# First eight adaLN weight units of a two-layer trunk kernel: from VectorE sums to plain fp32 blocks on TensorE

## The chip, the cores and the metric

The kernel runs on one core of one Trainium2 chip. The metric is the device time of one execution in microseconds; of several runs the median counts. Before the change it is 1581.6 us, the median of 3 runs (1580.66 to 1581.83).

## What is computed

A trunk of two transformer layers on 256 tokens of width 1024, all in fp32. Each layer modulates its normalised input with six vectors of 1024 numbers (shift, scale and gate, for the mixer and for the feed-forward part) that come from one conditioning vector `c`:

```python
    c_act = jax.nn.silu(c)
    for layer in range(DEPTH):
        mod = c_act @ w_ada[layer] + b_ada[layer]
        shift_m, scale_m, gate_m, shift_f, scale_f, gate_f = [
            m[:, None, :] for m in jnp.split(mod, N_MOD, axis=-1)]
        h = rms_norm(x, g_mix[layer]) * (1.0 + scale_m) + shift_m
        mixed = token_mixer(h, ...)
        x = x + gate_m * mixed
        h = rms_norm(x, g_ffn[layer]) * (1.0 + scale_f) + shift_f
        ...
        x = x + gate_f * y
```

The mixer has latent attention and stick-breaking attention side by side; layer 0 has a dense SwiGLU, layer 1 one with 8 experts. `c_act @ w_ada[layer]` is a product of one row of 1024 with a matrix of 1024 x 6144. The change is about the first 2048 columns of it in layer 0, which are `shift_m` and `scale_m`: nothing of layer 0 can be multiplied before they are known.

## The kernel before, in words

Weights come from HBM as a stream of units of up to 1 MB (4 blocks of 128 rows by 512 columns, 128 x 2048 in SBUF) into the 7 slots of `raw`. SyncE issues the loads in the order of the list `stream`, in `load` (L352 issues); a load into a slot waits until the unit that was there has been used. Each unit has a use: "split" (ScalarE copies it into `w_hi`, `hi`, L467; VectorE subtracts to get `w_lo`, `lo`, L728; TensorE multiplies with three products, L1240 to L1242), "pe" (TensorE reads it in fp32 as it is, `plain_unit`, counted by `plain_used`) and "dve" (below, counted by `vec_used`). Before the change "pe" is the use of `w_uq` and `w_ukv` alone.

The ada units are pairs: chunk r of 512 columns has a half with rows 0 to 511 and one with rows 512 to 1023. In use "dve", `sum_unit` on VectorE multiplies each of the four 128-row blocks of a half with its column of `cols2` (the conditioning vector, 128 numbers to a column) and adds them up into `ring_sum` (or `ff_sum`): one operation on L797 for the first block of a chunk and seven on L799 for the others. After both halves the 128 partitions of the sum are still to be added, and TensorE does that with a vector of ones, in `across` (L1261: four fp32 matmuls with a 128 x 128 block of the sum as stationary operand and one moving column of ones; L1258 where a row is wanted). `crossed` counts these.

The stream begins with eight ada units, chunks 0 to 3 of layer 0. Each engine has its own order, written out by hand. At the start these are:

- SyncE: small rows, units 0 and 1, `x`, positions, units 2 to 6, and from unit 7 on each load behind the wait for its slot (unit 8 and 9 are the first two halves of `w_in`, 10 and 11 the next two, 12 an ada unit, 13 `w_in`, 14 ada, 15 `w_in`).
- VectorE: copy the two transposed constants to `cols1` and `cols2`; four `sum_unit`; `variance`, `normalise(0)` (writes `y`); four `sum_unit`; wait for `crossed` of 4; `mod_shift` (L762) and `mod_gain` (L768, L769) from bank 4; `lo(0)`; `split_operand` (L748, L750).
- TensorE: two transposes of constants; `across(0)`, `across(1)`; `transposes(0, 2)` (16 transposes of `y`, L1283); `across(2)`, `across(3)`; then the first product `rows_product(0, LAT, m)`.
- ScalarE: squares of `x` (L503), `hi(0)`, wait for `mod_done`, `evacuate` (L484, eight pieces of `hf` out of the banks with gain and shift), further `hi`.

At the start of layer 1 TensorE runs `across(12 + n, 2, 4 * n)` for n from 0 to 7 with nothing in between.

Of the kernel before, what the change touches and what calls it, by code (L numbers as in the profile page):

```python
# [16 lines left out]
P = 128  # L17
# [16 lines left out]
def trunk_kernel(nc, x_in, c_in, positions, w_ada, b_ada, g_mix, g_ffn, w_in, g_q_lat, w_uq, g_kv_lat,  # L34
                 w_ukv, g_grp_mla, g_grp_sb, w_out, w_ff_gate, w_ff_up, w_ff_down, w_router, b_router,
                 w_ex_gate, w_ex_up, w_ex_down, g_final, out):
    L, D, _ = w_ada.shape
    T = x_in.shape[1]
    G = T // P
    KD = D // P  # L40
# [16 lines left out]
    stream = []  # L57
# [5 lines left out]
    def k_rows(w, half, c0, n):  # L63

        return w[half * 512:(half + 1) * 512, c0:c0 + n].rearrange("(k p) n -> p k n", p=P)

    def add_ada(l, c, half):
        stream.append((k_rows(w_ada[l], half, c * 512, 512), 4, 512, "dve"))

    def add_cols(name, w, c0, n):  # L70
        for half in range(2):
# [29 lines left out]
    IN_FF = range(10, 20)  # L101
# [3 lines left out]
    ff_ada = {j: 1 for j in range(FF_FIRST, len(ff_order) - 1) if j % 4}  # L105
    ff_ada[FF_FIRST] = 2

    for u in ada_units[:8]:
        add_ada(*u)
    for l in range(L):  # L110

        ada = iter(ada_units[8:2 * IN_FF.start] if l == 0 else ada_units[2 * IN_FF.stop:])
# [61 lines left out]
    with ExitStack() as ctx:  # L174
# [540 lines left out]
        def _(dve):  # L715
# [55 lines left out]

            def gate_half(b, r, gate, half, bias, biases):

                dve.wait_ge(crossed, r + 1)
                dve.wait_ge(bias_in, 16 * biases)
                c = slice(half * 512, (half + 1) * 512)
                dve.tensor_tensor(gate[:, c], bias, bank[b][:, :], ALU.add).then_inc(gate_done, 1)  # L777

            vec = [0]

            def sum_unit():

                n = units_of["dve"][vec[0]]
                r, half = vec[0] // 2, vec[0] % 2
                vec[0] += 1
                w = unit_view(n)
                unit_wait(dve, n)
                if r not in IN_FF:
                    dst = ring_sum[:, r % 2, :]
                    if r >= 2 and half == 0:  # L790
                        dve.wait_ge(crossed, r - 1)
                else:
                    dst = ff_sum[:, r - IN_FF.start, :]
                for k in range(4):
                    ck = cols2[:, 4 * half + k:4 * half + k + 1]
                    if half == 0 and k == 0:
                        ins = dve.tensor_scalar(dst, w[:, k, :], ck, None, ALU.mult)  # L797
                    else:
                        ins = dve.scalar_tensor_tensor(out=dst, in0=w[:, k, :], scalar=ck, in1=dst, op0=ALU.mult, op1=ALU.add)  # L799
                    if k < 3:  # L800
                        link(ins)
                ins.then_inc(vec_used, 1)
                if half == 0:
                    dve.wait_ge(vec_used, vec[0])
# [41 lines left out]
            dve.tensor_copy(cols1[:, :], bank[0][:, 0:P]).then_inc(cols_done, 1)  # L846
            dve.tensor_copy(cols2[:, 0:30], bank[0][:, P:P + 30]).then_inc(cols_done, 1)
            dve.wait_ge(cols_done, 2)
            for _ in range(4):
                sum_unit()  # L850
            variance([(0, 2, D)])
            normalise(0)
            for _ in range(4):
                sum_unit()
            s = 0
            for l in range(L):
                m = ONE_LAYER * l
                RM = 4 if l == 0 else IN_FF.stop
                if l == 0:
                    dve.wait_ge(crossed, 4)  # L860
                    mod_shift(0, 0, 4, 0)
                    mod_gain(0, 0, 4, KD)
                    lo(s); s += 1
                    split_operand(m, hf)
                    lo(s); s += 1
                    lo(s); s += 1
                    rotation_angles()
                else:
                    variance([(0, 2, D)])
                    normalise(4 * l)  # L870

                    dve.wait_ge(crossed, IN_FF.stop)
                    for i in range(2):
                        mod_shift(1, i, 2, 2 * KD * i)
                        mod_gain(1, i, 2, 2 * KD * i + KD)
                    split_operand(m, hf)
                    lo(s); s += 1
# [62 lines left out]
                for i in range(6 + 2):  # L940
# [40 lines left out]
                    if i < 2 and l == 0:  # L981
                        sum_unit()
                    if i == 3 and l == 0:
                        dve.wait_ge(crossed, 8)
                        mod_shift(0, 1, 7, 0)
                    if 1 <= i <= 6:
                        j = i - 1
# [29 lines left out]
                for c in range(2):  # L1017
                    add_gated(gate_m, (ends["out", l, 0], ends["out", l, 1]), {0: 5 * l + 1, 2: 5 * l + 2},
                              lambda i: probs[:, i, :], (c,))
                    if (l, c) == (0, 0):  # L1020
                        dve.wait_ge(crossed, 10)
                        mod_gain(0, 1, 0, 0)
                if l == 1:
                    for half in range(2):
# [210 lines left out]
        def _(pe):  # L1235
# [16 lines left out]
            def across(r, b, c0=None):  # L1252


                pe.wait_ge(vec_used, 2 * r + 2)
                src = ff_sum[:, r - IN_FF.start, :] if r in IN_FF else ring_sum[:, r % 2, :]
                if c0 is None:
                    last = mm(bank[b][:, :], ones[:, :], src, start=True, stop=True)  # L1258
                else:
                    for j in range(4):  # L1260
                        last = mm(bank[b][:, c0 + j:c0 + j + 1], src[:, j * P:(j + 1) * P], ones[:, 0:1], start=True,  # L1261
                                  stop=True, skip_group_check=True)
                last.then_inc(crossed, 1)
# [65 lines left out]
            pe.transpose(bank[0][:, 0:P], rows1[:, :], ident[:, :])  # L1329
            pe.transpose(bank[0][:, P:P + 30], rows2[0:30, :], ident[0:30, 0:30]).then_inc(cols_tp, 1)  # L1330
            pe.wait_ge(cols_done, 2)
            across(0, 4, 0)
            across(1, 4, 4)
            transposes(0, 2)
            across(2, 4, 8)
            across(3, 4, 12)
            normed = 0
            for l in range(L):
                m = ONE_LAYER * l
# [346 lines left out]
```

## Time and profile before

| | |
|---|---|
| median of 3 runs | 1581.6 us (1580.66 to 1581.83) |
| span of the profiled execution | 1578.7 us |
| TensorE matmul busy | 1488.8 us (94%), 7418 recorded |
| VectorE busy | 1297.0 us (82%) |
| ScalarE busy | 952.1 us (60%) |
| moved by DMA | 466.58 MB, mean 296 GB/s |

The profile covers one execution. PE is TensorE's matmul records, PEld its weight loads, DVE VectorE, ACT ScalarE, SPq SyncE's queue. L12 is line 12 of the kernel. PEclk is the TensorE clock that was granted, as a share of 2.4 GHz: 1.00 is the upper level, 0.50 (1.2 GHz) the lower. One fp32 matmul with distinct operands is two records, since four matmuls of `across` give eight records on L1261; a transpose is one. TensorE's records overlap, so the pace of a stream is the difference of start times divided by the count, and not the duration of one.

### The profile page before, as it was taken

The numbers are of one execution on the slowest core, as the hardware profiler recorded it, in microseconds if no ns is written. First come the engines' busy times: TensorE is split into PE (matmuls) and PEld (weight loads), VectorE is DVE, ScalarE is ACT, GpSimd is POOL, SyncE is SP. The second block draws the span as 40 slices with busy tenths as digits, with TensorE's granted clock in tenths as the row PEclk, the third lists the DMA queues.
The fourth block names the chain that finished last, engine by engine and source line by source line (L and its number), as shares of the span: only waits on it lengthen the run. The fifth ranks groups of instructions, "written<-read, shape, count | busy, mean of one in ns | idle before, by whom it ended". The sixth has DMA issues, their size and how long they took to land.

```text
span 1578.7 us, 20138 instructions
## 1 busy us (share of the span) xinstructions
PE 1488.8 (94%) x7418; PEld 1224.5 (78%) x7418; DVE 1297.0 (82%) x1149; ACT 952.1 (60%) x889; POOL 5.0 (0%) x33
## 2 busy tenths in 40 slices
PE   2988899999997799999999999999999999999996
PEld 2867799998876587777878878878777787887885
DVE  6977888877677688888798798888888879879886
ACT  1645343334363577767677677677776767767764
POOL 0000000000000000000000000000000000000000
PEclk9998899998998899999999999999999999999998
DMA  9962599894613599999989989989999999998990
GB/s 336 328 240 81 174 338 324 310 323 141 219 49 119 192 359 367 323 338 360 338 318 366 348 319 363 356 299 357 366 329 333 365 337 315 380 334 323 361 363 31
DMA packets 203881, 466.58 MB, mean 296 GB/s; under 512 B 8734, under 2 KB 10940, under 8 KB 203836
## 3 DMA queue, kind: packets, MB, share of 16 engines
q1 hardware_dynamic: 203836, 465.98, 81.9%
q8 instruction: 29, 0.48, 0.1%
q14 instruction: 16, 0.13, 0.0%
HBM read 464.90 MB, written 1.05 MB: 295 GB/s over the span
## 4 chain that ended last, share of the span: by engine, by line
PE 88%; DVE 6%; ACT 4%; issue 2%; DMA 1%; SPq 0%; DVEq 0%; ACTq 0%
PE bank L1240 25%; PE bank L1242 25%; PE bank L1241 25%; PE bank L1562 2%; PE bank L1608 2%; ACT hgf L654 1%; DVE w_lo L1155 1%; DVE ring_sum L799 1%; ACT w_hi L666 1%; PE bank L1576 1%; PE bank L1283 1%; PE bank L1261 1%; PE bank L1440 1%; DMA raw<-in_w_ada 1%; PE bank L1418 1%
## 5 line engine op out<-in xcount | busy, mean ns | idle before, releaser
L1155 DVE TENSOR_TENSOR w_lo<-raw,w_hi 128x2048 fp32r<-128x2048 f32 x336 | 762.3, 2288 | 144.6 <-ACT w_hi L666 139.2
L666 ACT ACTIVATE w_hi<-raw 128x2048 fp32r<-128x2048 f32 x336 | 639.7, 1921 | 217.3 <-PE bank L1242 217.3
L1240 PE MATMUL bank<-w_hi,hg_hi 128*128 128x512 f32 x896 | 363.5, 406 | 7.0 <-DVE w_lo L1155 6.6
L1241 PE MATMUL bank<-w_lo,hg_hi 128*128 128x512 f32 x896 | 354.7, 396 | 0.0
L1242 PE MATMUL bank<-w_hi,hg_lo 128*128 128x512 f32 x896 | 354.7, 396 | 0.0
L1240 PEld LDWEIGHTS bank<-w_hi,hg_hi 128*128 128x128 f32 x896 | 168.7, 188 | 55.5 <-issue 10.0
L1242 PEld LDWEIGHTS bank<-w_hi,hg_lo 128*128 128x128 f32 x896 | 168.7, 188 | 40.9
L1241 PEld LDWEIGHTS bank<-w_lo,hg_hi 128*128 128x128 f32 x896 | 169.0, 189 | 36.2
L467 ACT ACTIVATE w_hi<-raw 128x2048 fp32r<-128x2048 f32 (+1 forms) x54 | 102.3, 1897 | 131.1 <-PE bank L1242 122.0
L1240 PE MATMUL bank<-w_hi,e_hi 128*128 128x512 f32 x448 | 177.9, 397 | 0.0
L1242 PE MATMUL bank<-w_hi,e_lo 128*128 128x512 f32 x448 | 177.2, 395 | 0.0
L1241 PE MATMUL bank<-w_lo,e_hi 128*128 128x512 f32 x448 | 177.1, 395 | 0.0
L728 DVE TENSOR_TENSOR w_lo<-raw,w_hi 128x2048 fp32r<-128x2048 f32 (+1 forms) x54 | 121.7, 2257 | 19.7 <-ACT w_hi L467 19.5
L1240 PE MATMUL bank<-h_hi,w_hi 128*128 128x256 f32 x448 | 128.2, 286 | 1.6 <-DVE gate_m L777 1.6
L1241 PE MATMUL bank<-h_lo,w_hi 128*128 128x256 f32 x448 | 126.8, 283 | 0.0
L1242 PE MATMUL bank<-h_hi,w_lo 128*128 128x256 f32 x448 | 126.7, 283 | 0.0
L1240 PEld LDWEIGHTS bank<-w_hi,e_hi 128*128 128x128 f32 x448 | 84.1, 188 | 24.9 <-DVE w_lo L1155 2.1
L1242 PEld LDWEIGHTS bank<-w_hi,e_lo 128*128 128x128 f32 x448 | 84.2, 188 | 20.3
L1241 PEld LDWEIGHTS bank<-w_lo,e_hi 128*128 128x128 f32 x448 | 84.3, 188 | 17.8
L1240 PEld LDWEIGHTS bank<-h_hi,w_hi 128*128 128x128 f32 x448 | 86.0, 192 | 4.2 <-DVE gate_m L777 3.2
L1241 PEld LDWEIGHTS bank<-h_lo,w_hi 128*128 128x128 f32 x448 | 86.1, 192 | 0.7 <-issue 0.5
L1242 PEld LDWEIGHTS bank<-h_hi,w_lo 128*128 128x128 f32 x448 | 86.0, 192 | 0.0
(245 smaller groups left out, 1527.5 us busy)
## 6 DMA issues: line engine op xcount, KB each, us to landing
raw<-in_w_ex_gate SPq DMA_DIRECT2D x112, 1024.0 KB, 6.2
raw<-in_w_ex_up SPq DMA_DIRECT2D x112, 1024.0 KB, 6.8
raw<-in_w_ex_down SPq DMA_DIRECT2D x112, 1024.0 KB, 6.5
raw<-in_w_ada SPq DMA_DIRECT2D x48, 1024.0 KB, 7.0
raw<-in_w_in SPq DMA_DIRECT2D x12, 1024.0 KB, 6.7
raw<-in_w_ff_gate SPq DMA_DIRECT2D x10, 1024.0 KB, 6.8
raw<-in_w_ff_up SPq DMA_DIRECT2D x10, 1024.0 KB, 6.6
raw<-in_w_ff_down SPq DMA_DIRECT2D x10, 1024.0 KB, 6.4
```

Of the source, the lines that this page charges most:

```text
L467: act_e.activation(w_hi[:, s % SPLIT, 0:words], raw[:, n % RAW, 0:words], ACT.Copy).then_inc(hi_done, 1)
L654: act_e.activation(hgf[:, k, :], bank[6 + k // 4][:, (k % 4) * P:(k % 4 + 1) * P], ACT.Identity, bias=mod[:, 1, 1, 0, k:k + 1], scale=mod[ ...
L666: act_e.activation(w_hi[:, (S0 + j) % SPLIT, :], raw[:, (N0 + j) % RAW, :], ACT.Copy).then_inc(hi_done, 1)
L728: dve.tensor_tensor(w_lo[:, s % SPLIT, 0:words], raw[:, n % RAW, 0:words], w_hi[:, s % SPLIT, 0:words].bitcast(F32), ALU.subtract).then_in ...
L799: ins = dve.scalar_tensor_tensor(out=dst, in0=w[:, k, :], scalar=ck, in1=dst, op0=ALU.mult, op1=ALU.add)
L1155: dve.tensor_tensor(w_lo[:, sl, :], raw[:, (N0 + j) % RAW, :], w_hi[:, sl, :].bitcast(F32), ALU.subtract).then_inc(lo_done, 1)
L1240: mm(o, lh, rh, start=first, stop=False, skip_group_check=True)
L1241: mm(o, lh, rl, start=False, stop=False, skip_group_check=True)
L1242: return mm(o, ll, rh, start=False, stop=last, skip_group_check=True)
L1261: last = mm(bank[b][:, c0 + j:c0 + j + 1], src[:, j * P:(j + 1) * P], ones[:, 0:1], start=True, stop=True, skip_group_check=True)
L1562: last = mm(bank[6 + k // 4][:, (k % 4) * P:(k % 4 + 1) * P], y[:, g, k * P:(k + 1) * P], sel[:, g, :], start=(k % 4 == 0 and g == 0), sto ...
L1608: last = pe.transpose(bank[2][:, a * P:(a + 1) * P], e_act[:, a * P:(a + 1) * P], ident[:, :])
```

## The change

The eight first ada units get use "pe". `sum_unit` no longer handles them: VectorE goes from the copies right to `variance` and `normalise(0)` and then waits for `plain_used` of 8 where it waited for `crossed` of 4. TensorE gets `ada_columns(r)`: for each of the two halves of chunk r it takes the unit as it lies in `raw`, and for each of 4 column blocks and 4 row blocks it does one fp32 matmul with the 128 x 128 weight block as stationary operand and one column of `cols2` as moving operand, accumulated over the 8 row blocks into column `4 * r + j` of bank 4. Chunks 0 to 2 come before `transposes(0, 2)`, chunk 3 after. All later chunks stay as they are; their semaphore counts are shifted by FIRST = 4.

```diff
-    def add_ada(l, c, half):
-        stream.append((k_rows(w_ada[l], half, c * 512, 512), 4, 512, "dve"))
+    def add_ada(l, c, half, use="dve"):
+        stream.append((k_rows(w_ada[l], half, c * 512, 512), 4, 512, use))
...
-    for u in ada_units[:8]:
-        add_ada(*u)
+    FIRST = 4
+    for u in ada_units[:2 * FIRST]:
+        add_ada(*u, use="pe")
...
             def sum_unit():
                 n = units_of["dve"][vec[0]]
-                r, half = vec[0] // 2, vec[0] % 2
+                r, half = vec[0] // 2 + FIRST, vec[0] % 2
...
-                    if r >= 2 and half == 0:
-                        dve.wait_ge(crossed, r - 1)
+                    if r >= FIRST + 2 and half == 0:
+                        dve.wait_ge(crossed, r - FIRST - 1)
...
             dve.wait_ge(cols_done, 2)
-            for _ in range(4):
-                sum_unit()
             variance([(0, 2, D)])
             normalise(0)
-            for _ in range(4):
-                sum_unit()
...
                 if l == 0:
-                    dve.wait_ge(crossed, 4)
+                    dve.wait_ge(plain_used, 2 * FIRST)
                     mod_shift(0, 0, 4, 0)
                     mod_gain(0, 0, 4, KD)
...
             def across(r, b, c0=None):
-                pe.wait_ge(vec_used, 2 * r + 2)
+                pe.wait_ge(vec_used, 2 * (r - FIRST) + 2)
...
             pe.wait_ge(cols_done, 2)
-            across(0, 4, 0)
-            across(1, 4, 4)
+            def ada_columns(r):
+                for half in range(2):
+                    w = plain_unit()
+                    for j in range(4):
+                        for k in range(4):
+                            kk = 4 * half + k
+                            last = mm(bank[4][:, 4 * r + j:4 * r + j + 1], w[:, k, j * P:(j + 1) * P],
+                                      cols2[:, kk:kk + 1], start=(r, kk, j) == (0, 0, 0), stop=kk == KD - 1,
+                                      skip_group_check=True)
+                    last.then_inc(plain_used, 1)
+
+            for r in range(FIRST - 1):
+                ada_columns(r)
             transposes(0, 2)
-            across(2, 4, 8)
-            across(3, 4, 12)
+            ada_columns(FIRST - 1)
```

## Rows read from the trace of the kernel before

**Rows 1.** The page, part 4: chain that ended last, by engine and by line (start).

```profile
PE 88%; DVE 6%; ACT 4%; issue 2%; DMA 1%; SPq 0%; DVEq 0%; ACTq 0%
```

**Rows 2.** Chain in order of time, 0 to 110 us: start, duration, what.

```profile
6.35 11.54 DMA raw<-in_w_ada
17.91 0.50 DVE ring_sum L797
...
36.97 0.76 DVE ring_sum L799
```

**Rows 3.** Chain, 38 to 44 us: from the last crossing to the first product.

```profile
37.77 1.88 PE bank L1261 x8
...
39.68 0.17 DVE mod L762
...
40.12 1.80 DVE w_lo L728
...
43.12 0.68 PE bank L1240
```

**Rows 4.** Timeline of VectorE, 9 to 34 us: start, duration, what, xcount, [idle before].

```profile
9.27 0.49 DVE L797 TENSOR_SCALAR ring_sum<-raw,cols 128x512 f32<-128x512 f32 x1 [2.77 <-DMA raw<-in_w_ada]
...
17.91 0.49 DVE L797 TENSOR_SCALAR ring_sum<-raw,cols 128x512 f32<-128x512 f32 x1 [2.64 <-DMA raw<-in_w_ada]
...
31.73 0.48 DVE L797 TENSOR_SCALAR ring_sum<-raw,cols 128x512 f32<-128x512 f32 x1
```

**Rows 5.** Timeline of TensorE, 15 to 105 us: crossings and transposes, same columns.

```profile
15.41 1.84 PE L1261 MATMUL bank<-ones,ring_sum 128*128 128x1 f32 x8 [9.34 <-DVE ring_sum L799]
...
23.96 1.86 PE L1261 MATMUL bank<-ones,ring_sum 128*128 128x1 f32 x8 [6.71 <-DVE ring_sum L799]
25.96 3.68 PE L1283 MATMUL bank<-ident,y 128*128 128x128 f32 x16
...
105.38 1.02 PE L1261 MATMUL bank<-ones,ring_sum 128*128 128x1 f32 x8 [0.83 <-ACT k_t L576]
```

**Rows 6.** TensorE at the start of layer 1, timelines of 363 to 392 us and of parts.

```profile
363.95 9.26 PE L1261 MATMUL bank<-ones,ff_sum 128*128 128x1 f32 x64
...
364.76 3.49 PE L1261 MATMUL bank<-ones,ff_sum 128*128 128x1 f32 x30
...
369.23 3.98 PE L1261 MATMUL bank<-ones,ff_sum 128*128 128x1 f32 x18
```

**Rows 7.** Stages there: width, busy (x) of PE, PEld, DVE, ACT, POOL, PEclk, DMA share, GB/s.

```profile
367.00:368.00 1.00, 1.00 (x12) 1.00 (x11) 0.96 (x2) 1.00 (x2) 0.00 (x0) 1.00 0.01 2
368.00:369.00 1.00, 1.00 (x10) 1.00 (x10) 0.16 (x1) 0.82 (x2) 0.00 (x0) 0.88 0.00 0
...
372.00:373.00 1.00, 1.00 (x6) 1.00 (x6) 0.00 (x0) 0.00 (x0) 0.00 (x0) 0.50 0.99 385
```

**Rows 8.** Timeline of TensorE, 363 to 392 us: what follows that stream.

```profile
374.09 3.67 PE L1283 MATMUL bank<-ident,y 128*128 128x128 f32 x16 [0.88 <-DVE mod L769]
377.66 0.69 PE L1240 MATMUL bank<-w_hi,h_hi 128*128 128x416 f32 x1
...
379.11 0.35 PE L1241 MATMUL bank<-w_lo,h_hi 128*128 128x416 f32 x1
```

**Rows 9.** Timeline of TensorE, 43 to 50 us: the first product of layer 0.

```profile
48.02 0.35 PE L1242 MATMUL bank<-w_hi,h_lo 128*128 128x416 f32 x1
```

**Rows 10.** Timeline of SyncE's queue, 0 to 110 us: start, duration (waits included), what.

```profile
19.89 5.21 SPq L352 DMA_DIRECT2D raw<-in_w_in  x2
...
37.75 2.34 SPq L352 DMA_DIRECT2D raw<-in_w_ada  x1
41.94 0.77 SPq L352 DMA_DIRECT2D raw<-in_w_in  x1
```

**Rows 11.** Accesses to raw, 0 to 75 us: issue of a load to its landing.

```profile
DMA to landing us min/median/max: 5.1/12.9/15.1
```

**Rows 12.** Stages, columns as in rows 7: TensorE once layer 0 is being multiplied.

```profile
50.00:55.00 5.00, 5.00 (x28) 4.87 (x27) 4.20 (x21) 4.66 (x4) 0.00 (x0) 1.00 1.05 387
```

More of the change, by code:

```diff
@@ L772, in gate_half @@
             def gate_half(b, r, gate, half, bias, biases):
-                dve.wait_ge(crossed, r + 1)
+                dve.wait_ge(crossed, r - FIRST + 1)
                 dve.wait_ge(bias_in, 16 * biases)
@@ L870, in _ @@
                     normalise(4 * l)
-                    dve.wait_ge(crossed, IN_FF.stop)
+                    dve.wait_ge(crossed, IN_FF.stop - FIRST)
                     for i in range(2):
@@ L983, in _ @@
                     if i == 3 and l == 0:
-                        dve.wait_ge(crossed, 8)
+                        dve.wait_ge(crossed, 8 - FIRST)
                         mod_shift(0, 1, 7, 0)
@@ L1020, in _ @@
                     if (l, c) == (0, 0):
-                        dve.wait_ge(crossed, 10)
+                        dve.wait_ge(crossed, 10 - FIRST)
                         mod_gain(0, 1, 0, 0)
```

## Prediction

> **What bounds the kernel now.** I read the page's chain first. It says 88% PE [rows 1]: over the whole span TensorE sets the time, so what matters for an edit at the start is when TensorE can begin its dense work and whether that shifts everything behind it. Then I read the chain in order of time for the first 110 us. It begins with loads: the reader is to see that it goes through a load of an ada unit until 17.9 us, then through VectorE's sums, one operation after another on L797 and L799, until 37.7 us [rows 2], then through the last crossing, `mod_shift` and `mod_gain`, `lo(0)` and one split, and reaches the first product at 43.12 us [rows 3]. From then on TensorE is full (5.00 us busy of 5.00 at 50 to 55 us [rows 12]), with short gaps in the attention later. So the start is a serial part whose end is the last crossing, at 37.77 + 1.88 = 39.65 us [rows 3]. The tail from there to the first product (3.47 us) stands unchanged in both kernels. Whatever moves 39.65 moves the end by as much, as long as the clock and the loads behind it are alike.
>
> **What is removed.** VectorE's eight sums (32 operations, 9.27 to about 37.7 us, [rows 2, 4]) and TensorE's four crossings at the start (eight records each, 1.84 to 1.88 us, [rows 3, 5]). The sums were on the path, so taking them off gives their place to whatever is next: the arrival of the units and TensorE's new work. The crossings go altogether.
>
> **What arrives when.** VectorE's first sum waited for unit 0 until 9.27 us and the third unit's until 17.91 us; the seventh unit was being read at 31.73 us [rows 4], so seven units are in by then. `ada_columns` can start at 9.27 us as well, since `cols2` is ready before.
>
> **What is added.** Each unit is 4 x 4 matmuls in fp32, each two records as on L1261 (four matmuls, eight records, [rows 5]), so 32 records to a unit and 8 x 32 = 256 in all. With 16 transposes between them TensorE has 272 records in a row. The price of one hangs on the clock, and the trace has the same form (128 x 128 fp32 stationary, one moving column) at both levels. Upper level: thirty records took 3.49 us and eight took 1.02 us [rows 5, 6]; the difference takes out the tail of the last one: (3.49 - 1.02) / 22 = 0.112 us. Lower level: eighteen took 3.98 us and eight 1.86 us: (3.98 - 1.86) / 10 = 0.212 us, or 0.214 with the crossing of 1.84 us [rows 5, 6]. I take 0.213. The moving column has nearly no part in this: a 128-column transpose is 3.68 / 16 = 0.23 us with its tail [rows 5]. The load of the stationary block sets the pace, and the change buys eight times the blocks: 128 matmuls where the crossings had 16.
>
> **Which level of the clock.** This decides all. The reader is to see three things. At the start the clock column reads 1.00 from the first microsecond, but the crossings at 15.41 and 23.96 us take 1.84 and 1.86 us, where the one at 105.38 takes 1.02 [rows 5]; the durations are those of the lower level (1.2 GHz), and I go by them. Second, the crossing at 23.96 us and the transposes behind it, 5.7 us with hardly a gap, end with transposes still at 0.23 us each [rows 5]: that stretch did not bring the clock up. Third, at the start of layer 1 there is just the stream that the change makes, 64 records of one moving column back to back. It begins right behind dense products at the upper level; with TensorE busy 1.00 of 1.00 us all through, the granted clock reads 1.00 at 367 us, 0.88 at 368 and 0.50 at 372 [rows 6, 7], and eighteen of its last records are at the lower pace. So this stream lost the upper level while the engine was never idle. It isn't to be expected that a longer one of the same kind gains it. I take 0.213 us for all 272 records.
>
> The Trainium skill ("TensorE: Matmul & The Clock Gate", section "Why this matters for your kernels") advises to keep TensorE busy continuously to get past the gate to the full clock; by that advice the new stream would run fast, and rival A below is what it would give. The same page, section "LDWEIGHTS (loading the stationary operand)", prices a weight load by its columns, 128 / 1.2 = 107 ns. The 0.112 us of the upper level agree; the 0.213 us of the lower level are twice it. By 107 ns, 272 records would be 29.1 us and the stream would end at about 38.4 us, no later than the crossings end now.
>
> **The sum.** 256 x 0.213 = 54.5 us, transposes 16 x 0.213 = 3.4 us, tail of the last record 1.84 - 8 x 0.213 = 0.1 us. Start 9.27, end 9.27 + 54.5 + 3.4 + 0.1 = 67.3 us. No unit makes it wait: TensorE uses one in 32 x 0.213 = 6.8 us, so it asks for the third at 22.9 us (there at 17.91) and the seventh at 9.27 + 6 x 6.8 + 3.4 = 53.5 us (there at 31.73) [rows 4]. Against 39.65 us that is +27.7 us. The profiled span of 1578.7 us would become 1606.4; 2.9 us lie around the span in the median, 1581.6, so the forecast is 1581.6 + 27.7 = 1609.3 us.
>
> **What I cost at nothing, and its cover.**
> - The start's clock of the first product. Now the spell from 43.12 us to the first record at 0.35 us at 48.02 us [rows 9] is slow, 4.9 us; in layer 1 it is 1.45 us (377.66 to 379.11, behind slow transposes, [rows 8]). A slow spell costs half its length. In the new kernel the product again comes 3.47 us after a one-column stream, so I take the same 4.9 us; the ends are (1.45 - 4.9) / 2 = -1.7 us and, for a spell twice as long, +2.4 us.
> - Unit seams. TensorE's stream on L1261 in layer 1 is eight `across`, each with a wait of its own, and thirty records went over three or more such seams at the even pace, so 0. Upper end: crossing to transposes, 25.96 - (23.96 + 1.86) = 0.14 us each [rows 5], eight of them: +1.1 us.
> - SyncE's queue. Loads from unit 7 on now wait for TensorE: unit 7 is issued at 9.27 + 6.8 = 16.1 us, units 8 and 9 (the first `w_in` halves, now around 19.9 to 25.1 us, [rows 10]) at 22.9 and 29.7, unit 13 at 60.3, unit 14 at 67.3 and unit 15 at `lo(0)`, about 70 us. A load landed at most 15.1 us after its issue [rows 11], so unit 8 is in by 38 us, long before `hi(0)` counts. Unit 14 used to be issued 43.12 - 37.75 = 5.4 us before the first product (end of the wait included, start read), now 70.8 - 67.3 = 3.5 us; unit 15 as before, 1.2 us ahead of it [rows 10]. Price: 0, upper end +1.9 us.
> - VectorE's new wait. Behind `plain_used` of 8 stand `mod_shift`, `mod_gain`, `lo(0)` and the splits, and ScalarE's `evacuate` waits for them; that is the order which stood behind `crossed`, so nothing more than the shift. The time that VectorE gains lies in front of that wait and help nobody.
> - A spell at the upper level. The transposes in mid-stream could bring the clock up, as the ones of layer 1 came shortly before a rise [rows 8], and the columns behind would lose it again after 368.8 - 363.95 = 4.8 us or so [rows 6, 7]. That would pass 4.8 / 0.112 = 43 records instead of 22.5, worth 20.5 x 0.213 = -4.4 us. I take 0, since the transposes at 25.96 us didn't do it.
>
> **Rivals.**
> A, not slower: the stream of blocks is work enough for the upper level. Place: TensorE from 9.27 us. At the upper level all along, 272 x 0.112 = 30.5 us, end 39.9 us, +0.2; the first product then starts fast and gains 4.9 / 2 = 2.4 us: 1579.4 us. With the first 4.9 us slow (23 records) the rest takes 249 x 0.112 = 27.9 us, end 42.1 us, +2.5 - 2.4: 1581.7 us. Both are no change. For it: the engine is busier than it ever was at the start. Against: rows 6 and 7. It decides from where the level is up for more than about nine tenths of the stream (each tenth is worth 2.7 us).
> B, slower still: matmuls that accumulate into the same column wait for each other's end. Place: the four row blocks of a column, adjacent in the new order. Then a record costs its own duration rather than a pace. Eight slow records took 1.84 us and seven paces of them are 1.49, so one lasts 1.84 - 1.49 = 0.35 us [rows 5]: 256 x 0.35 + 3.4 = 93 us, end 102.3 us, +62.6, 1644.2 us. Against: the two records of one crossing matmul go into one column too, at 0.213.
> C, the change doesn't do what it says: the sums weren't the bound and the arrival of units was, so that the end hardly moves however they are summed. In that case the new stream would be hidden behind the loads. But from the third unit, at 17.91, to the seventh, by 31.73 us, they come within 13.8 / 4 = 3.5 us of each other [rows 4], and a unit takes TensorE 6.8 us at the lower level. It could only hold together with A, at 1580 us.
>
> **How the numbers follow.** Forecast 0.88; A with C 0.07; B 0.03; 0.02 for a gain I haven't seen (upper level, and a shorter tail). Lower end of the forecast: 1609.3 - 1.7 - 4.4 = 1603.2; upper end: 1609.3 + 2.4 + 1.1 + 1.9 = 1614.7. The forecast alone holds more than 8 in 10, so the range is its own, 1603 to 1615. About 0.2%, 3.2 us, is what a measurement of this kernel can tell from no change. Faster 0.02, same 0.06, slower 0.92.
>
> **What the next profile would show.** If right: TensorE's records of the new columns run from about 9.3 to 67.3 us, 256 of them, 0.213 us apart, with 16 transposes before the last 64; VectorE idle until then, its wait for TensorE some 40 us long; the first product at 70.8 us; TensorE busy from 9.3 us on and the time between the first product and the end as before, 1578.7 - 43.1 = 1535.6 us, within 2 us. The clock step is wrong if the columns stand 0.112 us apart; the arrival step if TensorE waits for loads between units; the step on accumulation if they stand further apart than 0.213. The forecast of the whole is wrong if the stretch behind the first product changes by more than 3 us, for then loads or clock behind it are not alike.

## The result, and the profile after

The changed kernel takes 1608.03 us (median of 4 runs, 1604.17 to 1608.71), the one before 1581.13 us in the same comparison (4 runs, 1579.69 to 1581.83). The ratio is 1.0161, with a 95% interval of 1.0145 to 1.0178 (the two medians alone give 1.0170): 26.9 us slower by the medians. The span of the profiled execution went from 1578.7 to 1606.6 us, +27.9 us.

First TensorE's timeline from 9 to 76 us, the counterpart of [rows 5] and [rows 9] (start, duration, what, xcount, idle before):

```profile
9.23 41.09 PE L1338 MATMUL bank<-cols,raw 128*128 128x1 f32 x192 [3.14 <-DMA raw<-in_w_ada]
50.17 3.65 PE L1280 MATMUL bank<-ident,y 128*128 128x128 f32 x16
53.62 13.65 PE L1338 MATMUL bank<-cols,raw 128*128 128x1 f32 x64
70.76 0.69 PE L1237 MATMUL bank<-w_hi,h_hi 128*128 128x416 f32 x1 [3.49 <-DVE h_lo L751]
...
75.97 0.35 PE L1237 MATMUL bank<-w_hi,h_hi 128*128 128x416 f32 x1
```

The reader is to see one unbroken row of work: 256 records of the new blocks and 16 transposes from 9.23 to 67.27 us, with no wait for a load inside. The difference of the two groups gives the pace: (41.09 - 13.65) / 128 = 0.214 us. The first product starts at 70.76 us, 27.64 us later than before [rows 3].

Who waited for whom, 0 to 76 us (total, times, longest):

```profile
DVE mod L763 <- PE bank L1338: 48.6, 1, 48.6
ACT hf L485 <- DVE mod L770: 31.7, 1, 31.7
```

What was VectorE's sums between loads and crossings [rows 2] has turned into one wait of VectorE for TensorE, 48.6 us long. The loads are no part of it: the DMA, full until about 65 us in the kernel before, moved 153 GB/s between 40 and 50 us here, since its slots were full and nobody freed them faster. These are the stages (width, busy of PE, PEld, DVE, ACT, POOL, PEclk, DMA share, GB/s):

```profile
20.00:30.00 10.00, 10.00 (x49) 10.00 (x48) 0.00 (x0) 0.00 (x0) 0.00 (x0) 1.00 1.05 386
...
40.00:50.00 10.00, 10.00 (x49) 10.00 (x49) 0.00 (x0) 0.00 (x0) 0.00 (x0) 1.00 0.46 153
```

SyncE's queue, to be held against [rows 10]:

```profile
23.04 7.20 SPq L353 DMA_DIRECT2D raw<-in_w_in  x2
...
67.31 0.37 SPq L353 DMA_DIRECT2D raw<-in_w_ada  x1
69.58 0.37 SPq L353 DMA_DIRECT2D raw<-in_w_in  x1
```

Unit 14 leaves at 67.31 and unit 15 at 69.58 us, as forecast, and neither is missed later: from the first product to the end it is 1578.7 - 43.12 = 1535.6 us before and 1606.6 - 70.76 = 1535.8 us after. The whole loss lies ahead of the first product.

### The profile page after: what moved, and what is told of

The parts are those of the page before. It is cut to its first block, busy times and chain, and to the rows that moved or that the text cites. A ratio compares the mean times of both kernels' runs of the same rounds, so it can differ in the third digit from the quotient of the medians.

```text
span 1606.6 us, 20546 instructions
## 1 busy us (share of the span) xinstructions
PE 1536.1 (96%) x7642; PEld 1273.1 (79%) x7642; DVE 1274.6 (79%) x1117; ACT 951.8 (59%) x889; POOL 5.0 (0%) x33
## 3 DMA queue, kind: packets, MB, share of 16 engines
HBM read 464.90 MB, written 1.05 MB: 290 GB/s over the span
## 4 chain that ended last, share of the span: by engine, by line
PE 90%; DVE 4%; ACT 4%; issue 1%; DMA 0%; SPq 0%; DVEq 0%; ACTq 0%
PE bank L1237 25%; PE bank L1238 24%; PE bank L1239 24%; PE bank L1338 3%; PE bank L1572 2%; PE bank L1618 2%; ACT hgf L655 1%; PE bank L1280 1%; DVE w_lo L1152 1%; ACT w_hi L667 1%; PE bank L1586 1%; PE bank L1450 1%; PE bank L1258 1%; PE bank L1428 1%; PE bank L1380 1%
## 5 line engine op out<-in xcount | busy, mean ns | idle before, releaser
L1237 PEld LDWEIGHTS bank<-w_hi,e_hi 128*128 128x128 f32 x448 | 84.2, 188 | 24.9 <-DVE w_lo L1152 2.1
```

The lines of the kernel that those rows point to most:

```text
L1237: mm(o, lh, rh, start=first, stop=False, skip_group_check=True)
```

## Experiments

Times of the kernel before in these comparisons are 1580.09 us (first four runs), 1580.4 us (next four) and 1580.46 us (last three).

### 1. Half the blocks

```diff
-                        for k in range(4):
+                        for k in range(2):
                             kk = 4 * half + k
                             last = mm(bank[4][:, 4 * r + j:4 * r + j + 1], w[:, k, j * P:(j + 1) * P],
```

> Leaves out half of the work of the new stream: of each unit only two of the four row blocks are multiplied, so the first shift and scale are incomplete. Theory (TensorE's stream of blocks at the lower clock level sets the start, 0.213 us a record): 128 records instead of 256. Units 0 and 1 take 3.4 us each from 9.2 us, TensorE then waits for the third unit until about 17.9 us, and the other six units and the 16 transposes take 6 x 3.4 + 3.4 = 23.9 us: last record at about 41.8 us, first product at 45.3 us instead of 70.8 us, time 1608.0 - 25.5 = 1582.5 us. Rival (arrival of the units is what counts, or VectorE's freed time): the first product doesn't move by the records left out; with units arriving every 3.5 us it would come where it would come with the full stream, 70.8 us, or be held by another wait between the units.

Measured: 1581.78 us (one run). TensorE's timeline, 7 to 80 us:

```profile
9.17 6.96 PE L1338 MATMUL bank<-cols,raw 128*128 128x1 f32 x32 [2.98 <-DMA raw<-in_w_ada]
17.28 13.81 PE L1338 MATMUL bank<-cols,raw 128*128 128x1 f32 x64 [1.15 <-DMA raw<-in_w_ada]
...
34.41 6.83 PE L1338 MATMUL bank<-cols,raw 128*128 128x1 f32 x32
44.72 0.69 PE L1237 MATMUL bank<-w_hi,h_hi 128*128 128x416 f32 x1 [3.49 <-DVE h_lo L751]
```

With 128 records less the first product comes 70.76 - 44.72 = 26.0 us earlier and the time falls by 26.3 us. The 128 records are worth 27.3 us at 0.213 us; 1.15 us of that goes into the wait for the third unit, the only one that TensorE ever waits for. So the records themselves are the path, and even half of them only come near the kernel before (1580.09 us).

### 2. The other order of the blocks

```diff
-                    for j in range(4):
-                        for k in range(4):
+                    for k in range(4):
+                        for j in range(4):
```

> Same work; within a unit the row block is the outer loop and the column block the inner one, so that matmuls that add into one column are no longer neighbours. Theory: nothing changes, 0.213 us a record, first product at 70.8 us, time 1608 us within 3. Rival B (matmuls into one column wait for each other): the records come closer than 0.213 us and the first product comes earlier; with 0.112 us a record it would be at 43 us.

Measured: 1607.83 us (one run), the first 192 records 41.09 us as in the changed kernel, first product at 70.71 us. Whether the matmuls into one column are neighbours makes no difference, and rival B is out.

### 3. Sixty-four moving columns

```diff
+        WIDE = 64
+        colw = sb("colw", [P, KD + WIDE], where=pre)
...
-                            last = mm(bank[4][:, 4 * r + j:4 * r + j + 1], w[:, k, j * P:(j + 1) * P],
-                                      cols2[:, kk:kk + 1], start=(r, kk, j) == (0, 0, 0), stop=kk == KD - 1,
+                            last = mm(bank[4 + (4 * r + j) // 8][:, (4 * r + j) % 8 * WIDE:((4 * r + j) % 8 + 1) * WIDE],
+                                      w[:, k, j * P:(j + 1) * P],
+                                      colw[:, kk:kk + WIDE], start=(kk, j) == (0, 0) and 4 * r % 8 == 0, stop=kk == KD - 1,
```

> The same 128 stationary blocks, but each is streamed with 64 moving columns instead of one (the first is the one that is wanted, the others are filling and land beside it in PSUM, from where only every 64th column is read). Theory 1 (the lower clock level is what makes a record 0.213 us, and it comes from the stream having so little to move): the clock comes up a few us after 9.2 us, the records then stand about 0.112 us apart, the stream ends at about 42 us and the first product starts at the upper level at about 45.6 us; time 1608.0 - 25 - 2.4 = about 1580.5 us, no slower than before the change. Theory 2 (an fp32 block read out of the weight buffer costs 0.213 us whatever the clock or the moving columns): records stay at 0.213 us and the time at 1608 us. Theory 3 (the clock comes up but 64 fp32 columns cost more than one): records between 0.112 and 0.213 us.

Measured: 1600.67 us (4 runs, 1600.13 to 1601.61), ratio to before 1.0125, interval 1.0105 to 1.0144. TensorE's timeline:

```profile
9.35 41.19 PE L1344 MATMUL bank<-colw,raw 128*128 128x64 f32 x192 [3.13 <-DMA raw<-in_w_ada]
50.33 3.62 PE L1286 MATMUL bank<-ident,y 128*128 128x128 f32 x16
53.74 7.46 PE L1344 MATMUL bank<-colw,raw 128*128 128x64 f32 x64
64.69 0.69 PE L1243 MATMUL bank<-w_hi,h_hi 128*128 128x416 f32 x1 [3.49 <-DVE h_lo L755]
```

Neither theory as written: 192 records at 0.21 us, as slow as with one column, then 16 transposes, and after them 64 records of the same form in 7.46 us, 0.117 us each with the tail of the last. The same instruction has both prices in one run, and the transposes stand between. The two paces are those of the two clock levels [rows 6, 7], and the half price came for 64 columns too, so the columns cost nothing of their own (theory 3 is out).

### 4. What VectorE's sums were worth

```diff
-                for k in range(4):
+                for k in range(3 if vec[0] <= 8 else 0, 4):
```

> The kernel before, where each of the first eight sums on VectorE is cut to the last one of its four operations (the first shift and scale are then incomplete); crossings stay. Shows what VectorE's sums were worth at the start with the arrival of the units as the next bound. Theory: units come every 2.7 to 3.5 us, the eighth by 31.4 to 35 us, then one operation of 0.76 us and a crossing of 1.9 us: crossing ends at 34 to 38 us instead of 39.65 us, time 1.5 to 5.5 us below before. Rival C of the prediction (the sums were hidden behind the loads): no gain, crossing ends at 39.6 us.

Measured: 1576.22 us (one run), first product at 38.73 us, 4.4 us earlier than before. VectorE's timeline, 8 to 46 us:

```profile
9.31 0.49 DVE L797 TENSOR_SCALAR ring_sum<-raw,cols 128x512 f32<-128x512 f32 x1 [2.63 <-DMA raw<-in_w_ada]
12.01 0.75 DVE L799 SCALAR_TENSOR_TENSOR ring_sum<-raw,cols,ring_sum 128x512 f32<-128x512 f32 x1 [2.22 <-DMA raw<-in_w_ada]
18.33 0.49 DVE L797 TENSOR_SCALAR ring_sum<-raw,cols 128x512 f32<-128x512 f32 x1 [5.58 <-DMA raw<-in_w_ada]
...
29.17 0.48 DVE L797 TENSOR_SCALAR ring_sum<-raw,cols 128x512 f32<-128x512 f32 x1 [1.88 <-DMA raw<-in_w_ada]
31.94 0.75 DVE L799 SCALAR_TENSOR_TENSOR ring_sum<-raw,cols,ring_sum 128x512 f32<-128x512 f32 x1 [2.29 <-DMA raw<-in_w_ada]
...
35.63 1.89 DVE L728 TENSOR_TENSOR w_lo<-raw,w_hi 128x1664 fp32r<-128x1664 f32 x1 [0.54 <-ACT w_hi L467]
```

and ScalarE's, in the same kernel:

```profile
34.01 1.59 ACT L467 ACTIVATE w_hi<-raw 128x1664 fp32r<-128x1664 f32 x1 [11.59 <-DMA raw<-in_w_in]
```

Each start of a sum shown here is now a landing: a unit every 2.7 us, the gap at `x` between the second and third, the eighth at 31.94 us, 5.8 us ahead of the end of the sums at 37.7 us [rows 2]. But the eighth unit is not what holds the first product now: `lo(0)` waited 0.54 us for ScalarE's copy of the first `w_in` unit, and that copy waited for its load until 34.01 us. From there it is 38.73 - 34.01 = 4.7 us to the first product whatever the sums do. So about 4.4 us were to be won at most, by any faster way of adding up, as long as that load comes no earlier. Rival C is out in its strict form, as the end does move, but it was near the truth: this is about all the change could have bought.

### 5. A hundred and twenty-eight moving columns

As the run with 64, with `WIDE = 128` and banks 4 to 7 (`bank[4 + r][:, j * WIDE:(j + 1) * WIDE]`).

> As the run with 64 moving columns, now 128 (four banks take them; the first column of each group is the one that is read, in five small operations on VectorE in place of three). With 64 the stream stayed at 0.213 us a record from 9.35 to 50.3 us and went on at 0.113 us after the transposes. Theory 1 (the clock level sets the pace, and streams of 128 columns bring it up as the transposes did at 53.7 us): the clock rises within some 5 us of 9.2 us, the records stand 0.112 us apart, the stream ends near 42 us, first product near 45.6 us, time about 1581 us. Theory 2 (it was something else about the transposes that raised the clock): 0.213 us throughout, first product near 71 us, time 1608 us.

Measured: 1583.67 us (10 runs, 1582.87 to 1588.03), ratio 1.0022, interval 1.0011 to 1.0033. TensorE's timeline:

```profile
9.20 24.12 PE L1356 MATMUL bank<-colw,raw 128*128 128x128 f32 x192 [2.96 <-DMA raw<-in_w_ada]
33.16 1.91 PE L1298 MATMUL bank<-ident,y 128*128 128x128 f32 x16
34.91 7.31 PE L1356 MATMUL bank<-colw,raw 128*128 128x128 f32 x64
45.83 0.69 PE L1255 MATMUL bank<-w_hi,h_hi 128*128 128x416 f32 x1 [3.62 <-DVE h_lo L755]
```

The last 64 records take 7.31 us here and 13.65 us in the changed kernel: the same 128 x 128 blocks, with 128 times as much to move, at little over half the price. The clock came up at about 14 us (11 records from 12 to 14 us, 19 from 14 to 16 us) and stayed. Theory 1 holds, and with the level of the clock 24.9 of the 27.6 us are gone. Of the 3.3 us that the median still lies above the kernel before, the stream accounts for 2.7: the first product comes that much later than at 43.12 us. The profiled execution is one of the three long ones (1587.63 us; seven of the ten are 1582.9 to 1584.4 us), and in it the rest of the kernel is longer too, 1585.9 - 45.83 = 1540.1 us. Stages of this run, with the matching one of before below:

```profile
45.83:55.83 10.00, 10.00 (x38) 9.67 (x39) 9.45 (x22) 6.39 (x6) 0.00 (x0) 0.70 1.05 387
445.83:465.83 20.00, 19.89 (x99) 14.67 (x99) 16.83 (x26) 14.05 (x40) 0.00 (x0) 0.86 0.00 1
```

```profile
443.12:463.12 20.00, 19.49 (x107) 14.49 (x106) 17.83 (x26) 14.47 (x40) 0.00 (x0) 1.00 0.00 1
```

The level fell in the pause of 3.6 us ahead of the first product and stayed down for 6 us, and in layer 1's attention there is a spell of the lower level (0.86) where the other kernel has none. Other stages go the other way: in the attention of layer 0 this run has 0.86 (105.83 to 125.83 us) where the kernel before has 0.74 (103.12 to 123.12 us). So where the 4.5 us behind the first product are lost isn't shown.

### 6. The clock raised first, 64 columns

The kernel of experiment 3 with 24 transposes of the identity ahead of the stream:

```diff
+            def fill(n, b=7):
+                for _ in range(n):
+                    pe.transpose(bank[b][:, 0:P], ident[:, :], ident[:, :])
+
+            fill(24)
             def ada_columns(r):
```

> The kernel with 64 moving columns, and ahead of the stream 24 transposes of the identity into a bank that nobody reads (from about 6.5 us, while no unit is there yet). Theory (a stream of 64 columns doesn't raise the clock but holds it once it is up, as after the transposes in the run before): stream at 0.112 us a record from about 11.6 us on, end near 42 us, first product near 45.6 us, time about 1580.5 us. Rival (the stream can't hold it for long): it falls back and the stream ends as late as in the run before, first product near 65 to 71 us, time 1600 to 1609 us.

Measured: 1582.77 us (10 runs, 1582.06 to 1586.59), ratio 1.0015, interval 1.0006 to 1.0025.

```profile
6.62 4.79 PE L1339 MATMUL bank<-ident 128*128 128x128 f32 x24 [0.55 <-DVE colw L854]
11.25 21.55 PE L1349 MATMUL bank<-colw,raw 128*128 128x64 f32 x192
32.64 1.92 PE L1286 MATMUL bank<-ident,y 128*128 128x128 f32 x16
34.39 7.26 PE L1349 MATMUL bank<-colw,raw 128*128 128x64 f32 x64
```

The stream that took 41.19 us takes 21.55 us, and nothing in it differs but what ran ahead of it. It stayed in the level in which it found the clock, low in the run with 64 columns alone and high here. The first product came at 45.13 us (45.6 expected); the time is 2.3 us above the expectation. Its first records were slow again, for 3.2 us, which at half its length is 1.6 us of this; the rest is open.

The Trainium skill ("TensorE: Matmul & The Clock Gate", section "Part 4: PE-mode transpose") says that the full clock doesn't engage for transposes. Here it did, for fp32 transposes that the trace lists as MATMUL without telling the mode: 24 of them were all that ran in the 4.8 us ahead of a stream at the full pace. The measurement decides.

### 7. The kernel before with a raised first product

```diff
             across(2, 4, 8)
+            fill(17)
             across(3, 4, 12)
+            fill(15)
```

(`fill(n)` as in experiment 6.)

> The kernel before, with 17 transposes of the identity ahead of the last crossing and 15 behind it, into a bank that nobody reads, in the time in which TensorE waits. Prices the slow spell of the first product. Theory: the last crossing and the mod steps come when they came (39.65 us) or 0.5 us later, the first product at about 43.1 us starts at the upper level, its spell of 4.9 us is gone and half of it is won: 2.4 us less than before, 1577.7 us. Rival (the slow spell costs nothing, since the split of the weights on VectorE and ScalarE is the bound there): the time stays at 1580.1 us.

Measured: 1579.2 us (10 runs, 1576.75 to 1584.39), ratio 0.9996, interval 0.9985 to 1.0007: no change that can be told.

```profile
26.15 3.47 PE L1283 MATMUL bank<-ident,y 128*128 128x128 f32 x16
32.06 1.31 PE L1261 MATMUL bank<-ones,ring_sum 128*128 128x1 f32 x8 [2.44 <-DVE ring_sum L799]
...
37.97 1.05 PE L1261 MATMUL bank<-ones,ring_sum 128*128 128x1 f32 x8 [1.28 <-DVE ring_sum L799]
38.88 2.85 PE L1334 MATMUL bank<-ident 128*128 128x128 f32 x15
42.51 0.68 PE L1240 MATMUL bank<-w_hi,h_hi 128*128 128x416 f32 x1 [0.77 <-DVE h_lo L750]
...
46.42 0.35 PE L1242 MATMUL bank<-w_hi,h_lo 128*128 128x416 f32 x1
```

The last crossing was at the upper pace (1.05 us for eight against 1.88), which brought the first product forward by 0.6 us, but the 15 transposes took 2.85 us, so the level fell among them, and the product was slow for 3.9 us. The profile doesn't support the 2.4 us; neither does it show the spell to be free. The question stays open by this run.

The first two lines show something else. Up to there the program is that of the kernel before, and in this execution the level came up at the end of the 16 transposes of `y`: they took 3.47 us where they took 3.68 [rows 5], and the next crossing 1.31 us instead of 1.87. The same instructions did it in one execution and not in the other.

### 8. Both engines side by side

Chunks 0 and 2 on TensorE with 64 columns, 1 and 3 on VectorE:

```diff
-    for u in ada_units[:2 * FIRST]:
-        add_ada(*u, use="pe")
+    ON_PE = (0, 2)
...
+    for n, u in enumerate(ada_units[:2 * FIRST]):
+        add_ada(*u, use="pe" if n // 2 in ON_PE else "dve")
...
+            fill(24)
...
+            ada_columns(0)
             transposes(0, 2)
+            fill(26)
+            ada_columns(2)
+            across(1, 4, 4, WIDE)
+            fill(30)
+            across(3, 5, 4, WIDE)
+            fill(24)
```

> A version meant to be faster than both: chunks 0 and 2 on TensorE with 64 moving columns, chunks 1 and 3 as sums on VectorE with crossings, so that the two engines work side by side; transposes of the identity (24, 26, 30 and 24) fill TensorE's waits so that the clock stays up. Theory: bound by the arrival of the eighth unit (31.94 us with one operation a unit) plus VectorE's four operations and the last crossing: VectorE ends at about 35 us, crossing at 36 us, first product at 39.5 us and at the upper level: 3.6 + 2.4 us less than before, 1574 us. Rival (TensorE's share doesn't get through in time, since the clock isn't up): chunk 2 at 0.213 us a record ends at 37.5 us and the crossings after it at 41 us, then no faster than before, 1580 us or more.

Measured: 1580.34 us (12 runs, 1575.69 to 1583.54), ratio 0.9999, interval 0.9987 to 1.0010. The profiled execution is one of the short ones, 1575.69 us, with a span of 1574.0 us:

```profile
35.42 1.05 PE L1271 MATMUL bank<-ones,ring_sum 128*128 128x1 f32 x8
36.33 2.82 PE L1346 MATMUL bank<-ident 128*128 128x128 f32 x24
40.03 0.43 PE L1250 MATMUL bank<-w_hi,h_hi 128*128 128x416 f32 x1 [0.88 <-DVE h_lo L758]
```

The start does what was meant: first product at 40.03 us, 3.1 us earlier than before, and at the upper level from its first record (0.43 us where it is 0.68 us otherwise). The median doesn't follow; 1574 us was expected. Within these twelve runs the length goes with the mean granted clock: 1575.7 and 1575.9 us at 0.978, four of 1582.3 to 1583.5 us at 0.973 or 0.974. In the 35 runs of the kernel before beside them it does not: 1578.5 us at 0.974, 1579.6 us at 0.979, 1584.6 us at 0.976. So the mean clock doesn't explain a run's length by itself.

### 9. The clock raised first, one column

The changed kernel with the 24 transposes of experiment 6.

> The changed kernel as it is, one moving column, with the same 24 transposes of the identity ahead of the stream as in the run with 64 columns (there the stream then held 0.112 us a record throughout). Theory (one moving column loses the upper level, as the 64 records at the start of layer 1 did after 4.8 us): stream from about 11.4 us, at most some 5 us of it at 0.112 us a record (43 records) and the other 213 at 0.213 us, 16 transposes at 0.213 us: end at 11.4 + 4.8 + 45.4 + 3.4 = 65.0 us, first product at 68.5 us, time about 1606 us. Rival (once it is up, busy weight loads hold the level whatever moves): end near 42 us, first product near 45 us, time about 1582 us.

Measured: 1602.99 us (one run), first product at 66.98 us. Stages (columns as above):

```profile
14.00:15.00 1.00, 1.00 (x11) 1.00 (x11) 0.00 (x0) 0.51 (x1) 0.00 (x0) 1.00 1.01 344
15.00:16.00 1.00, 1.00 (x10) 1.00 (x10) 0.00 (x0) 1.00 (x3) 0.00 (x0) 0.89 1.01 358
16.00:17.00 1.00, 1.00 (x6) 1.00 (x6) 0.17 (x1) 0.69 (x3) 0.00 (x0) 0.50 1.03 395
...
20.00:25.00 5.00, 5.00 (x25) 5.00 (x25) 0.00 (x0) 0.00 (x0) 0.00 (x0) 0.50 1.05 387
...
52.00:55.00 3.00, 3.00 (x24) 3.00 (x22) 0.00 (x0) 0.00 (x0) 0.00 (x0) 0.78 0.71 274
55.00:58.00 3.00, 3.00 (x23) 3.00 (x24) 0.00 (x0) 0.00 (x0) 0.00 (x0) 0.79 0.13 9
```

The stream of one column lost the level 4 us after its start (11.80 us) with TensorE busy 1.00 of 1.00 us, as the 64 records of layer 1 did after 4.8 us [rows 6, 7]. The run also settles what the clock column couldn't say for the changed kernel. There it reads 1.00 from the first microsecond; here, where a fall has been recorded, it reads 0.50, and the pace is the same: 25 records in 5 us, 49 in 10 us there. The second spell of the upper level, after the transposes (0.78 and 0.79), is why the product came 1.5 us ahead of the expectation.

### 10. The first chunk alone

```diff
-    FIRST = 4
+    FIRST = 1
...
-            for r in range(FIRST - 1):
-                ada_columns(r)
+            ada_columns(0)
             transposes(0, 2)
-            ada_columns(FIRST - 1)
+            across(1, 4, 4)
+            across(2, 4, 8)
+            across(3, 4, 12)
```

> The change for the first chunk alone (two of the eight units, 64 records on TensorE with one moving column); the other six units stay sums on VectorE with crossings, normalise ahead of them. Theory: TensorE's 64 records run from 9.2 to 22.9 us beside VectorE's sums, which are continuous from the third unit (18.3 us) or the end of normalise (18.8 us): 6 x 2.98 = 17.9 us, end at 36.7 us instead of 37.7, last crossing at 38.6 instead of 39.65 us, first product at 42.1 us: 1.0 us less than before, too little to be told from no change in the time, but plain in the profile. Rival (any unit on TensorE at the lower clock delays): first product later than 43.1 us.

Measured: 1579.3 us (10 runs, 1578.68 to 1581.66), ratio 0.9991, interval 0.9982 to 1.0001. First product at 42.06 us, 1.06 us earlier, as expected:

```profile
9.32 13.78 PE L1341 MATMUL bank<-cols,raw 128*128 128x1 f32 x64 [3.20 <-DMA raw<-in_w_ada]
22.97 3.38 PE L1283 MATMUL bank<-ident,y 128*128 128x128 f32 x16
26.19 0.95 PE L1261 MATMUL bank<-ones,ring_sum 128*128 128x1 f32 x8
...
42.06 0.69 PE L1240 MATMUL bank<-w_hi,h_hi 128*128 128x416 f32 x1 [3.56 <-DVE h_lo L751]
```

Here nobody waits for the 13.8 us of TensorE's blocks: they lie beside VectorE's wait for `x`, the normalising and the first sums, which start at 18.78 us. That is also why two units less for VectorE bring so little, as in the kernel before it adds up the first two from 9.27 us on, while `x` is still to come. Of the forms of this change that were tried it has the lowest ratio: 1.2 us less by the medians, 1.06 us by the trace, with an interval that just takes in no change.

### 11. The shared version again

> The shared version a second time, for another profile: its runs went from 1575.7 to 1583.5 us, with a mean granted clock of 0.978 in the shortest and 0.973 in the longest. Theory (the 5 us won at the start are there in every run, and what differs is how long the clock is down in the attention stages): first product again at 40.0 us and at the upper level; if this run is one of the long ones, the time from there to the end is above 1534.0 us by what the clock column of the attention stages shows. Rival (the start itself varies): first product at another time than 40.0 us, and the rest as before.

Measured: 1577.2 us (one run), span 1575.5 us, first product at 40.09 us and again at once at the upper level, 1575.5 - 40.09 = 1535.4 us from there to the end where it was 1534.0 us. The start is the same in both. The attention of layer 0, from 60 to 80 us behind the first product, in the two executions:

```profile
100.00:120.00 20.00, 16.84 (x72) 11.72 (x72) 15.84 (x25) 11.84 (x31) 0.00 (x0) 0.74 0.41 151
```

```profile
99.50:119.50 20.00, 16.61 (x66) 12.08 (x64) 14.79 (x24) 11.69 (x30) 0.00 (x0) 0.67 0.45 164
```

The longer one has the lower clock in that stage, 0.67 against 0.74. That doesn't explain its length: experiment 3's profile has 0.66 in the same stage and the shortest stretch behind the first product of all, 1533.7 us, and the kernel before has 0.74 and 1535.6 us. Both profiles are of short executions, too; where those of 1583 us lose their 6 us was not seen, and it stays open.

## Why the prediction was right, point by point

The forecast was 1609.3 us in a range of 1603 to 1615; 1608.03 us was measured, and a chance of 0.92 stood on slower.

- **What bounds it.** That the last crossing sets the first product and that this shifts the end one to one: the part behind the first product is 1535.6 and 1535.8 us, and in the experiments 1533.7 to 1540.1 us. The step held for the change. It is no law to within 5 us, as experiments 5 and 8 show.
- **Price of a record.** 0.213 us forecast, 0.214 measured. End of the stream 67.3 us forecast, 67.27 measured. This was the whole sum, and it rested on [rows 5 to 7].
- **VectorE's wait.** Some 40 us forecast, 48.6 us measured: `normalise` was done at 18.8 us, and the wait ran from there to 67.3 us. Nothing in the sum hung on it.
- **The clock.** The lower level for the whole stream, read from durations against a column that said 1.00; experiment 9 confirms the reading. The advice of the Trainium skill's page to keep TensorE busy continuously ("TensorE: Matmul & The Clock Gate", "Why this matters for your kernels") did not bring the level up for this stream: it was busy 58 us without a gap. By the same page of the Trainium skill, section "LDWEIGHTS (loading the stationary operand)", a weight load of 128 columns is estimated at 128 / 1.2 = 107 ns: near the 0.112 us of a record at the upper level, and half of the 0.214 us that was paid.
- **"The moving column has nearly no part in this."** True of a record's price at a given level and wrong as a statement on the stream. The number of moving columns went with the level: 0.214 us with one, 0.117 with 64 once the level was up, 24.12 us for 192 records with 128.
- **Waits and queues at no cost.** Seams: 0, no idle time in the stream. SyncE: loads at the forecast times, nothing missed. Accumulation: 0 (experiment 2). The slow spell of the first product: 4.9 us taken, 75.97 - 70.76 = 5.2 us measured, worth 0.15 us.
- **A spell at the upper level after the transposes.** Priced at -4.4 us and taken as 0, because the transposes at 25.96 us had not raised the clock. In the profiled execution it didn't happen. In experiments 3, 9 and 10 it did, behind the same 16 transposes, and in experiment 7 at their end, where the program ahead of them is that of the kernel before. So the reason given, that the transposes at 25.96 us didn't do it, was one execution's, and that the term came out at 0 in the profile was luck. One of the four runs of the changed kernel is 1604.17 us, 3.6 to 4.5 us under the others, about the size of the price; there is no trace of it, so whether that is the cause is open.
- **Rival A was priced too low.** It gave 1579.4 to 1581.7 us and "no change". Experiments 5 and 6 made its condition true with more moving columns, and 1583.67 and 1582.77 us came out, a little slower than before. The term that failed is the 2.4 us that a fast first product was to bring, beside an end that came 2.0 to 2.7 us later than before: the level fell in the 3.5 us ahead of that product, for 6 us in experiment 5 and for 3.2 us in experiment 6 (45.13 to 48.32 us).
- **Rival C.** Loads were said to come every 3.5 us at most; it is 2.7 us. The gain to be had by taking the sums away was never put in numbers in the prediction; it is 4.4 us (experiment 4), and what ends it is the first `w_in` load. Against it the change spent 54.7 us of TensorE.

## What to carry to other kernels

Before moving a matrix-vector product to TensorE, count its stationary blocks: the price went by block, with 1, 64 or 128 moving columns, and here it was, at the lower level of the clock, 0.214 us for a record and 0.43 us for an fp32 block, against 0.75 us of VectorE for four such blocks. Look for a stretch of the same form in the trace and read its pace and the granted clock at its end, not at its start; a busy engine is no sign of the upper level. And first price what the removed work can give at most, by the next thing that is late (here the load of the first `w_in` unit, which left 4.4 us). A gain of a few us at the start need not show at the end: the 3.1 us of experiment 8 are in both of its traces and not in its median, and why is open.

## What was not expected of the hardware

- A stream of 64 moving columns kept whichever level it met: 41.19 us for 192 records started at the lower one, 21.55 us at the upper. One of a single column lost the upper level twice in experiment 9 with TensorE never idle, and one of 128 columns rose to it without help.
- Transposes alone brought the clock up (24 in 4.8 us, experiment 6). The 16 transposes of `y` behind work at the lower level did so in experiments 3, 7, 9 and 10 and did not in the kernel before, the changed one and experiments 1, 2 and 4; between the kernel before and experiment 7 no instruction ahead of them differs.
- The column of the granted clock reads 1.00 at the start of a span until the first change is recorded, while the pace is the lower level's.
- A start that was 3.1 us shorter in both of its traces left the median unchanged: 1580.34 against 1580.4 us, with runs over 7.9 us.
